# Weights of the down projections kept in pairs of half slots, and the first norm's work set in another order

### What does this kernel compute?

```
x = x + (gated RG-LRU branch and top-64 attention branch, merged) @ w_out      # first block
xn = rmsnorm(x);  up = xn @ w_up                                               # 1024 x 6144
x = x + (gelu(causal_conv3(up[:, :3072])) * up[:, 3072:]) @ w_down             # 3072 x 1024
x = x + sigmoid(rmsnorm(x) @ w_ple_gate) * (p @ w_ple_proj)
x = x + 0.5 * swiglu(rmsnorm(x), ffn1_w_in (1024 x 5632), ffn1_w_out (2816 x 1024))   # second block
x = x + (chunked-band attention and differential attention, gated, merged) @ w_o
x = x + 0.5 * swiglu(rmsnorm(x), ffn2_w_in, ffn2_w_out)
out = rmsnorm(x)
```

### What was edited?

1. **Slots of the down units.** Unit j now uses slot (start + j // 2) % 3 and half j % 2: pairs of neighbours share a slot (`slot`, `half`, `behind`). The order of the products is the same.
2. **Where they are rounded and split.** `units_turned`: in the third last hidden tile of an up projection ACT and DVE take down units 0 and 1, in the second last units 2 and 3, in the last none; before it was one in each, and 3, 4, 5 in the down projection. In UP1 DVE took the rest of the last two tiles ahead of `add_halves` (`rest_first`); now all rests stand at the end of their tile. ACT's table load for the root moves behind units 4 and 5.
3. **x** comes whole on SP's queue.
4. **First norm.** `round_unit(2)` on ACT moves ahead of the squares of x's second half; `rest_unit(2)` on DVE ahead of the statistics; `round_unit(3)` ahead of `copy_inv(0)`; the copies of x ahead of the two products with `root`; the two transposes of `spread_inv(0)` into the middle of unit 2. `POOL_LOWS[0]` goes from 5 to 2, so that DVE makes six low parts and POOL two.
5. **Branches.** The rest of unit BA + 3 moves from ahead of `head_norm` behind the gating of the same step.

```diff
+def down_index(u):
+    return u - U[UNIT_NAME[u]] if UNIT_NAME[u].startswith("DN") else None
+def slot(u):
+    j = down_index(u)
+    return u % RING if j is None else (u - j + j // 2) % RING
 def half(u):
-    return (u - U[UNIT_NAME[u]]) // 3 % 2 if UNIT_NAME[u].startswith("DN") else 0
+    return 0 if down_index(u) is None else down_index(u) % 2
 def behind(u):
-    return 2 * RING if UNIT_NAME[u].startswith("DN") and u >= U[UNIT_NAME[u]] + 3 else RING
+    j = down_index(u)
+    if j is not None:
+        return 3 + j - j // 2 if j < 2 * RING else 2 * RING
+    for m in range(RING):
+        if u > m and UNIT_NAME[u - m - 1].startswith("DN"):
+            return 5 - m
+    return RING
+READY_BEFORE = {"DN1": (6, 9, 12, 15, 18, 21, 24, 26), "DN2": (6, 9, 12, 15, 18, 21, 24, 26), "DN3": (6, 9, 12, 15, 18, 21, 24, 24)}
+def units_turned(name, r, n_hidden):
+    u = U[name] + n_hidden
+    if not isinstance(r, int) or r < n_hidden - 3:
+        return (U[name] + r + 3,)
+    return ((u, u + 1), (u + 2, u + 3), ())[r - n_hidden + 3]
-POOL_LOWS = {0: 5, 2: 3, 4: 5}
+POOL_LOWS = {0: 2, 2: 3, 4: 5}
...
             for h in range(2):
-                sp.dma_start(xtok[:, 0, h * 512:(h + 1) * 512], xin[:, 0, h * 512:(h + 1) * 512]).then_inc(x_loaded[h], 16)
+                for i in range(2):
+                    sp.dma_start(xtok[:, i, h * 512:(h + 1) * 512], xin[:, i, h * 512:(h + 1) * 512]).then_inc(x_loaded[h], 16)
...
             square_tokens(0)
+            round_unit(2)
             square_tokens(1)
             act.wait_ge(stat_done, 1)
             act.activation(rms[:, :], msq[:, 0, :], ACT.Sqrt, bias=eps[:, :], scale=1.0 / D).then_inc(root_done, 1)
-            round_unit(2)
+            round_unit(3)
             copy_inv(0)
-            round_unit(3)
...
-                    round_unit(U[name] + r + 3, i)
+                    for u in units_turned(name, r, n_hidden):
+                        round_unit(u, i)
...
+            rest_unit(2)
             dve.wait_ge(sq_done, 2)
             dve.tensor_tensor(msq[:, 0, :], msq[:, 0, :], msq[:, 1, :], ALU.add).then_inc(stat_done, 1)
             norm_inverse(0)
-            rest_unit(2)
+            for e in range(4):
+                copy_x(e)
...
-                    rest_first = with_conv and r >= n_hidden - 2
-                    if rest_first:
-                        rest_unit(U[name] + r + 3, i)
                     add_halves(r, i)
...
-                    if not rest_first:
-                        rest_unit(U[name] + r + 3, i)
+                    for u in units_turned(name, r, n_hidden):
+                        rest_unit(u, i)
...
             for e in range(4):
-                if e:
+                if e > 1:
                     rest_unit(U["BA"] + e + 2)
...
+                if e == 1:
+                    rest_unit(U["BA"] + e + 2)
```

More of the change, by code:

```diff
@@ L86, in width @@
     return SLOT
+def down_index(u):
[3 more added lines that the diff above has]
+    return u % RING if j is None else (u - j + j // 2) % RING
 def half(u):
-    return (u - U[UNIT_NAME[u]]) // 3 % 2 if UNIT_NAME[u].startswith("DN") else 0
+    return 0 if down_index(u) is None else down_index(u) % 2
 def behind(u):
-    return 2 * RING if UNIT_NAME[u].startswith("DN") and u >= U[UNIT_NAME[u]] + 3 else RING
-LOADS = [sum(v % RING == u % RING and half(v) == half(u) for v in range(u)) for u in range(N_UNITS)]
-POOL_LOWS = {0: 5, 2: 3, 4: 5}
-LATE_BEFORE = {0: 0, 2: 3, 4: 8}
+    j = down_index(u)
[11 more added lines that the diff above has]
+    return ((u, u + 1), (u + 2, u + 3), ())[r - n_hidden + 3]
+LOADS = [sum(slot(v) == slot(u) and half(v) == half(u) for v in range(u)) for u in range(N_UNITS)]
+POOL_LOWS = {0: 2, 2: 3, 4: 5}
+LATE_BEFORE = {0: 0, 2: 6, 4: 11}
 LO, _at = {}, 0
@@ L344, in place @@
             c = half(u) * SLOT // 2
-            return tile[:, u % RING, c:c + width(u)]
+            return tile[:, slot(u), c:c + width(u)]
         def early_part(tile, b):
@@ L407, in load @@
                     sp.wait_ge(rest, u - behind(u) + 1 + 3 * i3)
-                transfers = pieces(raw[:, u % RING, half(u) * SLOT // 2:])
+                transfers = pieces(raw[:, slot(u), half(u) * SLOT // 2:])
                 for dst, src in transfers:
-                    sp.dma_start(dst, src).then_inc(loaded[half(u)][u % RING], LOADED // len(transfers))
+                    sp.dma_start(dst, src).then_inc(loaded[half(u)][slot(u)], LOADED // len(transfers))
             def load_early(name, c0):
@@ L586, in round_unit @@
             def round_unit(u, i3=0):
-                act.wait_ge(loaded[half(u)][u % RING], LOADED * (LOADS[u] + 1) + LOADED * i3)
+                act.wait_ge(loaded[half(u)][slot(u)], LOADED * (LOADS[u] + 1) + LOADED * i3)
                 if u >= RING:
@@ L1002, in ffn_down @@
             def ffn_down(name, n):
[L1004 removed]
                 def square(c):
[L1007 removed]
+                    xc, at = x[:, c:c + 1, :], 0 if c == 0 else 3 if c == 7 else 2 - c % 2
                     if 1 <= c < 7:
@@ L1012, in square @@
                         act.activation(xh[:, c:c + 1, :], xc, ACT.Copy, scale=param(NORMS[n], c)).then_inc(ux_high, 1)
-                    act.activation(squares[:, slot:slot + 1, :], xc, ACT.Square).then_inc(sq_done, 1)
-                for r in range(3):
-                    round_unit(U[name] + 3 + r)
+                    act.activation(squares[:, at:at + 1, :], xc, ACT.Square).then_inc(sq_done, 1)
+                begun = 4
                 for c in range(8):
+                    for u in range(U[name] + begun, min(U[name] + READY_BEFORE[name][c], N_UNITS)):
+                        round_unit(u)
+                    begun = READY_BEFORE[name][c]
+                    if c == 0:
+                        preload(ACT.Sqrt)
                     square(c)
-                    units = range(U[name] + 3 * c + 6, U[name] + 3 * c + 9) if c < 6 else range(U[name] + 24, U[name] + 26) if c < 7 else ()
-                    for u in units:
-                        if u < N_UNITS:
-                            round_unit(u)
             ffn_up("UP1", ACT.Gelu_apprx_tanh, H1, 1)
@@ L1337, in _ @@
             dve.tensor_tensor(by_half(widx), backwards(bank(0)[64:72, 0:T]), backwards(root[64:72, :]), ALU.mult).then_inc(read_d, 1)
-            for e in range(4):
-                copy_x(e)
             rest_unit(3)
@@ L1750, in add @@
                     dve.scalar_tensor_tensor(out=xc, in0=low, scalar=scale, in1=xc, op0=ALU.mult, op1=ALU.add).then_inc(read_d, 1)
-                for r in range(3):
-                    rest_unit(U[name] + 3 + r)
+                begun = 4
                 for c in range(8):
-                    if c == 7 and U[name] + 24 < N_UNITS:
-                        rest_unit(U[name] + 24)
+                    for u in range(U[name] + begun, min(U[name] + READY_BEFORE[name][c], U[name] + 25, N_UNITS)):
+                        rest_unit(u)
+                    begun = READY_BEFORE[name][c]
                     add(c)
@@ L1761, in ffn_down @@
                         unscaled_low(n, c, 1)
-                    if c < 6:
-                        for r in range(3):
-                            rest_unit(U[name] + 3 * c + 6 + r)
                 if name == "DN1":
@@ L2137, in _ @@
             half_pair(1, 1, (0, 1), **raw_parts)
-            spread_inv(0)
             half_pair(1, 1, (2,), **raw_parts).then_inc(mm_done, 1)
-            pair(2, parts=unscaled(0))
+            pair(2, parts=unscaled(0), between=lambda: spread_inv(0))
             pe.wait_ge(x_copied, 4)
@@ L2385, in one @@
                             first, last = k0 + k == 0, k0 + k == sum(pieces) - 1
-                            ins = three(ps[:, 0:T], u % RING, w0 + k * P, hidden[:, k0 + k, 0, :], hidden[:, k0 + k, 1, :], first, last)
+                            ins = three(ps[:, 0:T], slot(u), w0 + k * P, hidden[:, k0 + k, 0, :], hidden[:, k0 + k, 1, :], first, last)
                         for ks in (range(nk),) if c < 7 else ():
```

9 lines of the change are left out of this document (2 added, 7 removed).

### What did one profiled run look like?

The page is one execution under the profiler, slowest core; times in us unless marked ns, Lnnn a source line. Parts: engine busy times, 40 slices in busy tenths (PEclk is TensorE's granted clock), DMA queues, the critical chain, the costliest instruction groups (busy, mean ns, idle before and its releaser), DMA issues.

```text
span 1050.2 us, 18083 instructions
## 1 busy us (share of the span) xinstructions
PE 1037.2 (99%) x6894; PEld 948.7 (90%) x6894; DVE 776.7 (74%) x962; ACT 588.9 (56%) x831; POOL 183.8 (18%) x209
## 2 busy tenths in 40 slices
PE   8999999999999999999999999999999999999998
PEld 7899999899888887899888888999989998888887
DVE  5799875768999996558887866575686688878653
ACT  5665799445656555457545444446576455454442
POOL 0400001222311211012222221010000222222210
PEclk9999999999999999999999999999999999999999
DMA  7745366755766666466776576664434557765761
GB/s 232 243 148 159 121 203 198 241 161 162 198 172 188 187 178 196 120 204 195 204 199 185 140 215 181 201 200 160 160 122 161 161 161 201 197 180 143 218 183 41
DMA packets 289762, 186.94 MB, mean 178 GB/s; under 512 B 6719, under 2 KB 286342, under 8 KB 289702
## 3 DMA queue, kind: packets, MB, share of 16 engines
q1 hardware_dynamic: 289006, 184.97, 59.9%
q10 hardware_dynamic: 696, 1.14, 0.3%
HBM read 184.94 MB, written 1.08 MB: 177 GB/s over the span
## 4 chain that ended last, share of the span: by engine, by line
PE 83%; DVE 10%; ACT 3%; issue 3%; DVEq 0%; DMA 0%; ACTq 0%; POOL 0%; POOLq 0%
PE psum L1886 19%; PE psum L1922 18%; PE psum L2391 10%; PE psum L1891 10%; PE psum L2394 5%; DVE wl L1260 5%; PE psum L2443 3%; PE psum L1861 2%; PE psum L1863 2%; PE psum L1862 2%; DVE logit L1693 2%; PE psum L2446 1%; DVE page_x L1664 1%; ACT logit L979 1%; DVE page_x L1676 1%
## 5 line engine op out<-in xcount | busy, mean ns | idle before, releaser
L1260 DVE TENSOR_TENSOR wl<-raw,wh 128x2048 fp32r<-128x2048 f32 (+3 forms) x210 | 414.0, 1988 | 95.1 <-ACT wh L591 94.8
L591 ACT ACTIVATE wh<-raw 128x2048 fp32r<-128x2048 f32 (+3 forms) x211 | 329.9, 1582 | 26.2 <-PE psum L1863 11.9
L1886 PE MATMUL psum<-parts,wh 128*128 128x512 f32 x1226 | 294.1, 391 | 0.0
L1886 PEld LDWEIGHTS psum<-parts,wh 128*128 128x128 f32 x1226 | 224.9, 188 | 43.8 <-DVE wl L1260 0.5
L1922 PE MATMUL psum<-parts,wh 128*128 128x256 f32 x1120 | 203.3, 285 | 1.9 <-issue 1.1
L1922 PEld LDWEIGHTS psum<-parts,wh 128*128 128x128 f32 x1120 | 173.9, 192 | 3.6 <-issue 2.1
L1891 PEld LDWEIGHTS psum<-parts,wl 128*128 128x128 f32 x1226 | 158.0, 191 | 6.5
L1891 PE MATMUL psum<-parts,wl 128*128 128x256 f32 x1226 | 160.0, 283 | 0.0
L1922 PE MATMUL psum<-parts,wl 128*128 128x256 f32 x560 | 156.0, 283 | 0.0
L2391 PE MATMUL psum<-parts,wh 128*128 128x512 f32 x476 | 121.0, 394 | 2.6 <-POOL parts L1200 2.6
L957 ACT ACTIVATE page_q<-psum 128x512 f32<-128x512 f32 x68 | 40.4, 594 | 125.2 <-PE psum L1891 125.0
(11 more groups left out here) (267 smaller groups left out, 1223.5 us busy)
## 6 DMA issues: line engine op xcount, KB each, us to landing
raw<-in_ffn_w_in SPq DMA_DIRECT2D x88, 512.0 KB
raw<-in_w_up SPq DMA_DIRECT2D x48, 512.0 KB
raw<-in_w_in SPq DMA_DIRECT2D x23, 1024.0 KB
raw<-in_w_mix_in SPq DMA_DIRECT2D x20, 1024.0 KB
raw<-in_ffn_w_out SPq DMA_DIRECT2D x32, 448.0 KB
raw<-in_w_down SPq DMA_DIRECT2D x24, 512.0 KB
raw<-in_ffn_w_out SPq DMA_DIRECT2D x16, 512.0 KB
raw<-in_w_attn_br SPq DMA_DIRECT2D x4, 1024.0 KB
```

The costliest lines, as they stand in the source:

```text
L591: act.activation(place(wh, u), place(raw, u), ACT.Copy).then_inc(rounded, 1)
L1260: dve.tensor_tensor(place(wl, u), place(raw, u), place(wh, u).bitcast(F32), ALU.subtract).then_inc(rest, 1)
L1886: mm(banks[base + s], wh[:, u % RING, w:w + P], both[:, t0 + k, :, :].rearrange("p h t -> p (h t)"), start=(k == 0), stop=False)
```

### How fast was the old version?

| | |
|---|---|
| median of 3 runs | 1052.11 us (1051.79 to 1053.94) |
| the profiled execution | 1051.96 us, its span 1050.2 us, mean granted TensorE clock 0.998 |
| VectorE busy | 776.7 us (74%) |
| ScalarE busy | 588.9 us (56%) |
| GpSimd busy | 183.8 us (18%) |
| read from HBM | 184.94 MB, 177 GB/s over the span |

### Faster or slower?

Run time stayed within half a per cent, down by 0.26%.

| | before | after |
|---|---|---|
| median of 20 runs each | 1052.01 us (1049.74 to 1054.04) | 1049.89 us (1048.19 to 1051.43) |
| ratio | | 0.9974, 95% interval 0.9967 to 0.9982 |
| the profiled execution | 1051.96, span 1050.2, clock 0.998 | 1048.49, span 1046.7, clock 0.999 |

A forecast was written before the change was run, and what follows sets the result against it. TensorE, busy 99%, bounds the kernel, so only its waits and lower clock can be won. From 1051.96 us, -1.4 - 0.5 + 0.2 = -1.7 gives 1050.3, plus 0.15 for the median 1050.4; 8-in-10 range 1048.6 to 1051.9.

The forecast's parts named there:

- Start, -1.4: Kernel start up to pair(5): x by one queue, later root and two low parts by POOL together save 1.4 us.
- the first anchor: At about 34 us: DVE's product, tied to unit 4's landing, lets only 0.4 us of the earlier gains pass.
- The second term: First norm, unit 5: with two low parts instead of five on POOL, pair(5) starts sooner; bounds 1.1 and 1.5 us.
- BB, -0.5: Branch BB: head_norm without the rest ahead starts sooner and TensorE's 0.49 wait goes; -0.5 us, bounds 0.3 and 0.65.
- DN1, +0.2: UP1 into DN1: two rests held by POOL put the last tile's add 0.2 us later; bounds -0.4 and +0.9.
- DN2 and DN3, 0: UP2, UP3 into DN2, DN3: units 1 and 3 ready one tile sooner, nothing waited there before; 0 us.
- Rival B: DN1: the clock stays up, saving a further 1.5 us, 1048.9 us in the profiled execution; chance 0.22.
- Rival C: Start: its gain is lost again, half left 1051.1 us, none 1051.8; chance 0.22 together with units not sooner.
- Rival D: DN1, 393 to 403 us: late last products and a lower clock lasting twice as long, 1053.0 us or more; chance 0.06.
- The units are not sooner: DN1: loads land too late for two roundings per tile, +1.2 us, 1051.6; chance 0.22 together with the start's lost gain.

The follow-up runs named there:

- the profile with the lower clock: Changed kernel with the rest of BA's fourth unit ahead of the head norm again, as before the change; 1051.33 us.

### Why was the prediction right, and where not?

The forecast of 1050.4 missed the median by 0.5 and held it in its range. Its sum at a like clock, -1.7, met -1.9. That it came so close is in part luck: the terms were off and made up for each other.

- **Start, -1.4: 2.25 in the profile, 1.7 to 2.6 over the profiles that share this start.** The step that failed is the first anchor. The product behind unit 4's landing does bind, by the table even to 0.01. But I took its time for fixed, and later by the 0.14 that SP would be shifted. SP lost nothing: its issue of the first small transfer took 0.95 instead of 1.85 us, it was through at 11.46 as before (11.54), and the first rest, for which it waits, came 0.4 sooner. The landing came 0.8 sooner, and TensorE kept 1.13 instead of 0.4; since landings vary by 3 us between executions, how much of the 0.8 is the change's doing is not shown. So TensorE passed by its own pace, 0.06 behind what the landing allowed. The second term, 1.07 for the low parts, had about the right size (1.27 by experiment), though nearly all of it was the checks behind POOL's last part, and though POOL was through at 41.35, not at 38.0: an average of 1.74 was taken for a time that is 0.74 or up to 4.9, according to what VectorE does. It did no harm because TensorE, 8.90 behind its pass, came later still, at 41.81.
- **BB, -0.5: 0.75**, 0.1 outside my bounds. I took the wait for the loss; what TensorE loses is the distance between starts, 0.26 more.
- **DN1, +0.2: +0.25 for the add**, by the very mechanism: two rests held to 2.93, the waits kept. But at a like clock the stage is 0.5 longer than before (0.4 than with the old down projections), as the profile with the lower clock shows.
- **DN2 and DN3, 0: +0.27 and +0.26.** This step failed, by its mechanism and not only by its size. "Nothing waited there before" was true of the units, and not of POOL, whose split of the last product had run in VectorE's idle time. The idle time was removed, and the split took 1.5 longer. Given back by the wait, it brought both terms back to 0.
- **Rival B** (the clock stays up) came true in 8 runs of 20, and in the profiled one. I gave it 0.22 as if it were one state of the kernel; it is a share of its executions, and the median falls in the group that I had forecast. **Rival C** did not come: no new wait follows the start. **Rival D** did not come: the add stands at 392.12 in the time of before, not behind 393.5, and no wait reaches 2 us. A lower stretch twice as long, which was a part of it, did come, by the mean clock in 3 runs of 20, but in 10 of 30 of before as well. "The units are not sooner" did not come either: VectorE took the two rests in one go, without a wait for ACT.

The Trainium skill (SBUF — State Buffer, section SBUF: two separate sides) says that where VectorE's operation has two inputs in SBUF and GpSimd's reads SBUF, the one that starts first has the shared ports for its whole instruction. The trace agrees for one pair (1.80 instead of 1.21 for a rest begun 0.02 behind POOL's subtraction, at 390.34 above), and not for another with the same 0.02, in which the subtraction was held (last section). The 4.86 us here span 11 of VectorE's instructions with both inputs in SBUF, begun one behind the other: POOL did not get its turn between two of them, only at the row's end.

What is open: what decides, in a given execution, whether the clock falls in DN1. With 2.6 to 2.9 us of idle time in the third unit it fell, by the mean clock, in most runs of before and in 12 of 20 of after; with 0.43 + 2.07 in 5 of 6; with 1.2 to 1.9 in at most 1 of 22. So less idle time went with fewer falls, but the same waits had either outcome. Nor does the mean clock tell all: a run of before with 0.999 took 1051.32, in the midst of those with 0.998. Also open is why unit 4's landing varies by 3 us.

### What carries over to other kernels?

When work is moved into an engine's idle time, ask whose operation that idle time let run: here VectorE's pause was GpSimd's only turn, and a wait put into VectorE's list on purpose was worth 1.1 us. Ask as well what an engine still has to check behind the wait that ends last. A transfer that TensorE's work hangs on should be issued with some us to spare; its landing is a range, not a time. And where run times form groups, look at each run's mean clock before a difference between two profiles is explained.

### What did the runs show of the hardware?

- A two-input operation of GpSimd (128x256) beside an unbroken row of VectorE's operations with both inputs in SBUF ends 0.6 us behind the row, however long the row is: 2.78, 3.01, 3.86, 4.86 us, against 0.74 alone. Even its one-input cast went from 0.40 to 1.21.
- A check of a semaphore in TensorE's queue took 0.1 us each, and nine of them stood between POOL's last part and the first product of pair(5): 0.99 and 1.08 us.
- With starts 0.02 us apart either engine can win: POOL's subtraction at 387.07 against a rest at 387.09 held the rest. In the kernel with both rests behind the taps the same pair at 389.59 and 389.61 went the other way:

```profile
389.59 1.83 POOL L1226 TENSOR_TENSOR parts<-page_g,parts 128x256 f32 x1 [0.18 <-POOL parts L1224]
389.61 1.21 DVE L1286 TENSOR_TENSOR wl<-raw,wh 128x1024 fp32r<-128x1024 f32 x1
```

- Kernels with the same first 30 us differ by up to 0.8 us there. The moment at which the clock first rises differs too (between 4.2 and 6.6 us); how much of the 0.8 it makes was not worked out.
